# A two-layer transformer on one core: the gates of the one-hots move from VectorE to ScalarE, and the dots of the gathered experts move to later stages

## The chip, the cores and the metric

One Trainium2 chip, one of its cores. The metric is the device time of one execution in microseconds; lower is better.

## The reference, cut to what matters

The program computes one layer with a product-key mixture of experts (PEER) and then two further layers with a feed-forward part each. The change touches only PEER:

```python
def peer(h, w_query, sub_keys, expert_u, expert_v):
    q = (xt @ w_query).reshape(T, PEER_HEADS, 2, PEER_HALF)
    s = jnp.einsum('thpd,pkd->thpk', q, sub_keys)
    ...
    g = jax.nn.softmax(best, axis=-1)
    def one_block(args):
        u = expert_u[ib]
        a = jax.nn.gelu(jnp.einsum('thkd,td->thk', u, xb), approximate=False)
        w = (gb * a)
        return jnp.einsum('thk,thkd->td', w, expert_v[ib])
```

Each of 512 tokens picks 128 experts (8 heads, 16 each) out of 16384. An expert is a row of 1024 numbers in `expert_u` and one in `expert_v`. The result for a token is the sum of its experts' v rows, each weighted with its gate times gelu(u row dot token).

## The kernel before

Everything is float32. A dense product is done as three products of a high and a low half (`three`, lines 356 to 363): the weights come as chunks of 128 x 2048 in `stage` (2 buffers, loaded by SP in `load`, L309 to L313), ScalarE (ACT) copies the high half to `wH` (`split_hi`, L324), VectorE (DVE) subtracts to get the low half `wL` (`split_lo`, L329), and TensorE (PE) multiplies (L359, L362, L363). `wH` and `wL` have 4 buffers. A load waits for the DVE split of the chunk before the last; the ACT split waits until PE has begun the chunk three before.

PEER handles its tokens in two ways. The **gathered** tokens (the first 128, one per partition) fetch their experts' rows by indirect DMA on POOL (L1648) in 128 rounds of 512 KB for u and 128 for v, into 4 buffers `rows`. DVE does one dot per round for u (`row_dot`, L1218) and one weighted sum per round for v (`row_sum`, L1225). POOL issues the gather of round r once DVE has used round r-4. The **dense** tokens (the other 384) go through all experts: a u pass of 64 steps (each two units of 24 matmuls 128x384, gelu on ACT, L733, stored to `g_scratch`) and a v pass of 64 steps of 48 matmuls each. The weights of the dense tokens come from a table W: for each token a 128x128 matrix that is a product of two one-hot matrices, with the gate multiplied into one of them.

The order on each engine is written out by hand, with semaphores between the engines. The u pass has these stages:
- Steps 0 to 19, **selection**: DVE finds the top 16 of each head for the four token tiles (`tt` 0 to 3), with one `split_lo` at each of four fixed places per tile, and behind each of them, for tiles 2 and 3, some dots (`early_dots`, ROUNDS_A = 20 in all).
- Steps 20 to 43, **W build**: per step four groups of four tokens. For each group DVE makes `oneI`, `oneJ` and the gated `oneI` (`hits`, L1328, L1330, L1332; 4 buffers), PE multiplies them (`spread_four`, L1938) and ACT copies the result (`spread_copy`, L746). Four groups, a split behind the second, and 2 dots make a DVE step. A step of ACT is: `split_hi`, then for each half a gelu and two copies, then the stores.
- Steps 44 to 63, **dots stage**: per step a split and 3 dots; in the last four steps 12 dots in three steps.

Then comes the v pass. Its first operands need `peer_dve` (L1372, L1377) on DVE and `peer_act` (L790) on ACT. DVE does `peer_dve(0)` and `peer_dve(1)` behind all dots; ACT does `peer_act` ahead of the two gelus of step 63. Steps 2 to 61 of the v pass have 2 row sums each, steps 62 and 63 have 4. The last step of PE waits behind its first two matmul groups for the last row sum. SP's queue at the change from u to v is: the last u chunk, two loads of W (`wg`), `gate_load(0)` (L477), v chunks 0 and 1, `gate_load(1)`, v chunk 2, a wait for the stores of all gelus, v chunk 3 and so on.

In the loop of the W build DVE's order is:

```python
hits(4 * q + g, i)
if g == 1:
    split_lo(dve, C_PEER + W_FIRST + 2 + q, CHUNK, i, 4)
```

and on ACT `split_hi(act, C_PEER + W_FIRST + 2 + q, CHUNK, i, 4)` at the head of the same step q.

Of the kernel before, what the change touches and what calls it, by code (L numbers as in the profile page):

```python
# [12 lines left out]
ALU = mybir.AluOpType  # L13
# [68 lines left out]

W_FIRST = 20
W_END = W_FIRST + TD // 16
ROUNDS_A, ROUNDS_W, ROUNDS_C, ROUNDS_V = 20, 8, 12, ROUNDS // 16
assert ROUNDS_A + ROUNDS_W * (W_END - W_FIRST) // 4 + ROUNDS_C * (PEER_STEPS - W_END) // 4 == ROUNDS
D_ORDER = (4, 5, 6, 7, 0, 1, 2, 3)
GATE_AT = (5, 9, 13, 17)
INDEX_AT = (8, 12, 16, 18)
# [16 lines left out]
def build(nc, A, O):  # L106
    out = O.get("out")
    with ExitStack() as ctx:
# [6 lines left out]
        def sems(stage, *names):  # L115
            return {n: sem(stage + "_" + n) for n in names}
# [142 lines left out]
        def n_at(name, what):  # L259
            at = 0  # L260
            for n, tiles, split in NORMS:
# [8 lines left out]
                else:  # L270
# [10 lines left out]
        s_wo = sems("wout", "proj", "added")  # L281
        s_q = sems("query", "keys", "proj", "copied", "scores", "scopied", "top", "negbest", "gexp", "chosen",
                   "trans", "tcopied")
        s_w = sems("wbuild", "hits", "prod", "copied", "st0", "st1")
        s_u = sems("units", "a", "gelu", "st0", "st1")
        s_g = sems("rows", "tok", "copied", "at", "ld0", "ld1", "ld2", "ld3", "used", "gelu", "out")
        def row_landed(r, i=0, per=0):
# [244 lines left out]
        def _(act):  # L532
# [202 lines left out]
            def unit_store(s0, i=0):  # L735

                act.wait_ge(s_u["gelu"], 2 * s0 + 2 + 8 * i)
                act.dma_start(gd[s0 + 4 * i], ga[s0 % 2][:, :, :]).then_inc(s_u[f"st{s0 % 2}"], 16)

            def spread_copy(g0, i=0):  # L740

                par = (g0 // (TB // 4)) % 2
                if g0 % (TB // 4) == 0:
                    act.wait_ge(s_w[f"st{par}"], 16 * i)
                act.wait_ge(s_w["prod"], g0 + 1 + 16 * i)
                act.activation(wst[par][:, :, 4 * (g0 % (TB // 4)):4 * (g0 % (TB // 4)) + 4],  # L746
                               ps[:, 4 + g0 % 4, :].rearrange("p (t i) -> p i t", t=4),
                               ACT.Copy).then_inc(s_w["copied"], 1)
                if g0 % (TB // 4) == TB // 4 - 1:
                    act.wait_ge(s_w["copied"], g0 + 1 + 16 * i)  # L750
                    act.dma_start(wd[g0 // (TB // 4) + 2 * i], wst[par][:, :, :]).then_inc(s_w[f"st{par}"], 16)
# [14 lines left out]
                        gate_exp(tt)  # L766
            with act.Fori(0, (W_END - W_FIRST) // 4) as i:
                for q in range(4):
                    split_hi(act, C_PEER + W_FIRST + 2 + q, CHUNK, i, 4)
                    for m in range(2):  # L770
                        unit_gelu(W_FIRST + q, m, i)
                        for g in range(2):
                            spread_copy(4 * q + 2 * m + g, i)
                    unit_store(W_FIRST + q, i)
# [153 lines left out]
        def _(dve):  # L928
# [392 lines left out]
            def hits(g0, i=0, first=False):  # L1321

                par = g0 % 4
                if not first:
                    dve.wait_ge(s_w["prod"], g0 - 3 + 16 * i)
                def picked(r):
                    return fromsel[:, r, bass.ds(4 * g0 + 64 * i, 4)].unsqueeze(2).broadcast_to([P, 4, P])
                dve.tensor_tensor(oneI[par], iota4, picked(0), ALU.is_equal).then_inc(v_chain, 1)  # L1328
                chain.n += 1
                dve.tensor_tensor(oneJ[par], iota4, picked(1), ALU.is_equal)  # L1330
                dve.wait_ge(v_chain, chain.n + 16 * i)
                dve.tensor_tensor(oneI[par], oneI[par], picked(2), ALU.mult).then_inc(s_w["hits"], 1)  # L1332

            for q in range(4):
                for g in range(4):
                    hits(4 * q + g, first=q == 0)
                    if g == 1:
                        split_lo(dve, C_PEER + W_FIRST + 2 + q)
                for r in range(ROUNDS_W // 4):
                    row_dot(ROUNDS_A + ROUNDS_W // 4 * q + r)  # L1340
            n0 = chain.n
            with dve.Fori(1, (W_END - W_FIRST) // 4) as i:
                chain.n = n0 - 16
                for q in range(4):
                    for g in range(4):
                        hits(4 * q + g, i)
                        if g == 1:
                            split_lo(dve, C_PEER + W_FIRST + 2 + q, CHUNK, i, 4)
                    for r in range(ROUNDS_W // 4):
                        row_dot(ROUNDS_A + ROUNDS_W // 4 * q + r, i, ROUNDS_W)  # L1350
            chain.n = n0 + 16 * ((W_END - W_FIRST) // 4 - 1)
            with dve.Fori(0, (PEER_STEPS - W_END) // 4 - 1) as i:
                for q in range(4):
                    split_lo(dve, C_PEER + W_END + 2 + q, CHUNK, i, 4)
                    for r in range(ROUNDS_C * q // 4, ROUNDS_C * (q + 1) // 4):
                        row_dot(ROUNDS_A + ROUNDS_W * (W_END - W_FIRST) // 4 + r, i, ROUNDS_C)
            for q in range(4):
                split_lo(dve, C_V - 2 + q)
                for r in range(ROUNDS - ROUNDS_C + ROUNDS_C * q // 3, ROUNDS - ROUNDS_C + ROUNDS_C * (q + 1) // 3):
                    if q < 3:  # L1360
                        row_dot(r)
# [20 lines left out]
            peer_dve(0)  # L1382
            peer_dve(1)
            split_lo(dve, C_V + 2)
            split_lo(dve, C_V + 3)
            dve.wait_ge(s_g["gelu"], 1)
# [5 lines left out]
            with dve.Fori(0, PEER_STEPS // 4 - 1) as i:  # L1392
                for q in range(4):
                    peer_dve(2 + q, i)
                    for r in range(ROUNDS_V // 4):
                        row_sum(ROUNDS_V // 4 * q + r, i, ROUNDS_V)
            for s in range(PEER_STEPS - 2, PEER_STEPS):
                peer_dve(s, has_split=s + 2 < PEER_STEPS)
                for r in range(ROUNDS_V // 2):
                    row_sum(ROUNDS - ROUNDS_V + (s - PEER_STEPS + 2) * ROUNDS_V // 2 + r)  # L1400
            split_lo_at(dve, C_POOL)
            gain12 = gain1
            chain(dve.tensor_tensor(gain12[:, :], col("g_final", 0, KT), col("mix0", 0, KT), ALU.mult))
# [279 lines left out]
        def _(pe):  # L1683
# [247 lines left out]
                pe.transpose(ps[:, 4 + r, 0:P], chosen[:, r, :], tab[:, IDENT, :]).then_inc(s_q["trans"], 1)  # L1931

            def spread_four(g0, i=0, first=False):
                pe.wait_ge(s_w["hits"], g0 + 1 + 16 * i)
                if not first:
                    pe.wait_ge(s_w["copied"], g0 - 3 + 16 * i)
                for q in range(4):
                    m = pe.matmul(ps[:, 4 + g0 % 4, q * P:(q + 1) * P], oneJ[g0 % 4][:, q, :], oneI[g0 % 4][:, q, :],  # L1938
                                  start=True, stop=True)
                m.then_inc(s_w["prod"], 1)  # L1940
# [347 lines left out]
```

## Time and profile before

| | us |
|---|---|
| median of 3 runs | 3002.67 (2997.75 to 3002.9) |
| the profiled execution | 3001.21 |
| its span, first to last instruction | 2999.2 |
| PE busy, DVE busy, ACT busy, POOL busy | 2724.5, 2251.1, 1002.0, 454.6 |
| mean granted clock of TensorE | 0.954 of full |

"Busy" is the time in which an engine has an instruction under way. Matmuls overlap, so a row's mean duration of a matmul (0.34 us) is longer than the distance between two of them. Times of rows are microseconds from the start of the span.

### The profile page before, as it was taken

What the parts mean: (1) busy time and instruction counts of PE and PEld (TensorE: products, weight loads), DVE (VectorE), ACT (ScalarE), POOL (GpSimd) and SP (SyncE); (2) the same over time, 40 slices, a digit from 0 to 9 for tenths busy, and PEclk for the clock granted to TensorE, in tenths of its full rate; (3) what the DMA queues carried; (4) which work ended last, traced back from release to release, by engine and by line L of the source; (5) the groups of instructions that cost most, each with busy time, mean ns of one, the idle gap of its engine ahead of it and who ended that gap; (6) DMA issues with size and microseconds to landing.
All of it is one profiled execution on the core that took longest, in us unless ns stands there. A gap on an engine that the chain in (4) does not pass through costs nothing.

```text
span 2999.2 us, 38495 instructions
## 1 busy us (share of the span) xinstructions
PE 2724.5 (91%) x13529; PEld 2309.7 (77%) x13529; DVE 2251.1 (75%) x3533; ACT 1002.0 (33%) x1292; POOL 454.6 (15%) x307
## 2 busy tenths in 40 slices
PE   4976788997999999899999994999999987999997
PEld 2662456897999999799999992778777842788885
DVE  6467746999899976688888878777776465487877
ACT  3221434343444433233333333323323254322221
POOL 0000000013122246333333323200000000000000
PEclk8987899999999999899999997999999998999998
DMA  5234001256787899999999970232322200132321
GB/s 215 91 108 177 32 29 58 85 209 205 267 293 289 293 344 349 345 346 350 344 351 343 349 245 27 71 104 85 99 83 87 96 15 1 49 105 91 103 86 56
DMA packets 158886, 515.47 MB, mean 172 GB/s; under 512 B 11728, under 2 KB 77648, under 8 KB 127056
## 3 DMA queue, kind: packets, MB, share of 16 engines
q1 hardware_dynamic: 109696, 326.62, 31.2%
q0 software_dynamic: 36864, 134.23, 12.3%
q10 hardware_dynamic: 12240, 53.48, 4.4%
q8 instruction: 52, 0.85, 0.1%
q14 instruction: 34, 0.28, 0.0%
HBM read 461.86 MB, written 52.43 MB: 171 GB/s over the span
## 4 chain that ended last, share of the span: by engine, by line
PE 68%; DVE 18%; DMA 7%; issue 3%; ACT 2%; POOL 1%; DVEq 0%; SPq 0%; ACTq 0%
PE ps L359 20%; PE ps L363 19%; PE ps L362 19%; DMA sb_rows<-u_rows,sb_row_at 4%; PE ps L1938 3%; DVE sb_wL L329 2%; PE ps L1689 1%; DVE sb_rows L1218 1%; PE ps L2125 1%; DMA sb_ada<-w_ada_l 1%; DMA sb_stage<-w_ada_l 1%; DVE sb_stats L1589 1%; POOL sb_rows L1648 1%; DVE sb_ada_sum L1081 1%; PE ps L1872 1%
## 5 line engine op out<-in xcount | busy, mean ns | idle before, releaser
L359 PE MATMUL ps<-sb_hL,sb_wH 128*128 128x512 f32 (+1 forms) x2256 | 847.9, 376 | 93.8 <-DVE sb_hL L1441 35.0
L363 PE MATMUL ps<-sb_hH,sb_wH 128*128 128x512 f32 (+1 forms) x2256 | 828.9, 367 | 0.0
L362 PE MATMUL ps<-sb_hH,sb_wL 128*128 128x512 f32 (+1 forms) x2256 | 828.6, 367 | 0.0
L329 DVE TENSOR_TENSOR sb_wL<-sb_stage,sb_wH 128x2048 fp32r<-128x2048 f32 (+2 forms) x257 | 539.3, 2100 | 187.6 <-ACT sb_wH L324 185.1
L324 ACT ACTIVATE sb_wH<-sb_stage 128x2048 fp32r<-128x2048 f32 (+2 forms) x257 | 447.4, 1758 | 348.1 <-PE ps L359 182.6
L359 PEld LDWEIGHTS ps<-sb_hL,sb_wH 128*128 128x128 f32 x2256 | 427.6, 190 | 161.2 <-issue 69.1
L362 PEld LDWEIGHTS ps<-sb_hH,sb_wL 128*128 128x128 f32 x2256 | 427.9, 190 | 53.6 <-issue 5.8
L363 PEld LDWEIGHTS ps<-sb_hH,sb_wH 128*128 128x128 f32 x2256 | 427.2, 189 | 50.9
L359 PE MATMUL ps<-sb_waL,sb_wH 128*128 128x384 f32 x1024 | 346.9, 339 | 17.1 <-issue 14.5
L362 PE MATMUL ps<-sb_waH,sb_wL 128*128 128x384 f32 x1024 | 345.9, 338 | 0.0
L363 PE MATMUL ps<-sb_waH,sb_wH 128*128 128x384 f32 x1024 | 345.6, 338 | 0.0
L1648 POOL DMA_INDIRECT sb_rows<-u_rows,sb_row_at x128 | 197.5, 1543 | 730.4 <-DVE sb_rows L1218 370.8
L1485 DVE TENSOR_TENSOR sb_xT<-sb_xT,ps 128x512 f32<-128x512 f32 x352 | 225.9, 683 | 25.8 <-PE ps L363 25.7
L1648 POOL DMA_INDIRECT sb_rows<-v_rows,sb_row_at x128 | 190.1, 1485 | 351.3 <-DVE sb_tok L1225 326.1
L359 PEld LDWEIGHTS ps<-sb_waL,sb_wH 128*128 128x128 f32 x1024 | 193.8, 189 | 18.4 <-issue 14.8
L1218 DVE SCALAR_TENSOR_TENSOR sb_rows<-sb_rows,sb_tok 128x1024 f32<-128x1024 f32 x128 | 152.4, 1221 | 56.5 <-DMA sb_rows<-u_rows,sb_row_at 56.4
L363 PEld LDWEIGHTS ps<-sb_waH,sb_wH 128*128 128x128 f32 x1024 | 193.9, 189 | 0.0
L362 PEld LDWEIGHTS ps<-sb_waH,sb_wL 128*128 128x128 f32 x1024 | 193.9, 189 | 0.0
L1225 DVE SCALAR_TENSOR_TENSOR sb_tok<-sb_rows,sb_row_act,sb_tok 128x1024 f32<-128x1024 f32 x128 | 164.1, 1282 | 11.0 <-DMA sb_rows<-v_rows,sb_row_at 2.4
L359 PE MATMUL ps<-sb_faL,sb_wH 128*128 128x512 f32 x352 | 142.3, 404 | 15.7 <-issue 12.8
L840 ACT ACTIVATE sb_gel<-sb_gcv 128x512 f32<-128x512 f32 x44 | 27.8, 632 | 376.0 <-DVE sb_gcv L1510 375.9
L733 ACT ACTIVATE sb_ga<-ps 128x384 f32<-128x384 f32 x128 | 62.3, 490 | 233.7 <-PE ps L363 229.5
(340 smaller groups left out, 3390.9 us busy)
## 6 DMA issues: line engine op xcount, KB each, us to landing
sb_stage<-u_l SPq DMA_DIRECT2D x64, 1024.0 KB
sb_stage<-v_l SPq DMA_DIRECT2D x64, 1024.0 KB
sb_stage<-up_l SPq DMA_DIRECT2D x44, 1024.0 KB
g_scratch<-sb_ga ACTq DMA_DIRECT2D x64, 384.0 KB
w_scratch<-sb_wst ACTq DMA_DIRECT2D x12, 2048.0 KB, 9.7
sb_wg<-w_scratch SPq DMA_DIRECT2D x32, 768.0 KB
sb_scr<-g_scratch SPq DMA_DIRECT2D x64, 384.0 KB, 4.2
sb_stage<-down_l SPq DMA_DIRECT2D x44, 512.0 KB
```

What stands on the lines that cost most here:

```text
L324: act.activation(wH[k % SLOTS][:, 0:n], stage[k % STAGES][:, 0:n], ACT.Copy).then_inc(w_hi, 1)
L329: dve.tensor_tensor(wL[k % SLOTS][:, 0:n], stage[k % STAGES][:, 0:n], wH[k % SLOTS][:, 0:n], ALU.subtract).then_inc(w_split, 1)
L359: m = pe.matmul(dst, lh, rl, start=first, stop=False)
L362: pe.matmul(dst, ll, rh, start=False, stop=False)
L363: return pe.matmul(dst, lh, rh, start=False, stop=last)
L733: act.activation(ga[s0 % 2][:, m, :], ps[:, 2 * (s0 % 2) + m, 0:TD], ACT.Gelu).then_inc(s_u["gelu"], 1)
L1081: op = dve.scalar_tensor_tensor(ada_sum[:, :], w, sc[:, k:k + 1], ada_sum[:, :], ALU.mult, ALU.add)
L1218: dve.scalar_tensor_tensor(rows[r % 4][:, :], rows[r % 4][:, :], 1.0, tok[:, :], ALU.mult, ALU.mult, accum_out=column(row_act, r, i, per)) ...
L1225: dve.scalar_tensor_tensor(tok[:, :], rows[r % 4][:, :], column(row_act, r, i, per), tok[:, :], ALU.mult, ALU.add).then_inc(s_g["used"], 1)
L1485: dve.tensor_tensor(xT[:, d, :], xT[:, d, :], ps[:, 4 + d % 4, :], ALU.add).then_inc(s["added"], 1)
L1648: pool.indirect_dma_start(rows[r % 4][:, :], None, A["u_rows" if r < ROUNDS else "v_rows"], bass.IndirectOffsetOnAxis(ap=row_at[:, r % ROU ...
L1938: m = pe.matmul(ps[:, 4 + g0 % 4, q * P:(q + 1) * P], oneJ[g0 % 4][:, q, :], oneI[g0 % 4][:, q, :], start=True, stop=True)
```

## The change

The gate is no longer multiplied in by DVE. ACT multiplies it into `oneI` in place, token by token: four activations of 128x128 per group, each with a scale that is one column of `fromsel`. They stand at the head of each half step of ACT's W build: the gates of two groups, then (first half only) `split_hi`, then the gelu and the two copies. The gates wait for DVE's `oneI`; PE waits for `oneJ` and for the gates.

The 20 early dots leave the selection. The W build gets 12 rounds per four steps (3 per step) in place of 8, the dots stage keeps 12, and its last four steps have 8 (2 per step). `peer_dve(0)` and `(1)` go behind the splits of v chunks 0 and 1, ahead of the last dots; `peer_act(0)` and `(1)` go behind the stores of steps 62 and 63. In the v pass steps 2 to 5 have 0, 1, 2 and 3 row sums, steps 6 to 61 two each, the last two steps 5 each.

```diff
-ROUNDS_A, ROUNDS_W, ROUNDS_C, ROUNDS_V = 20, 8, 12, ROUNDS // 16
+ROUNDS_A, ROUNDS_B, ROUNDS_W, ROUNDS_C, ROUNDS_L, ROUNDS_V = 0, 12, 12, 12, 8, ROUNDS // 16
...
+            def gated(g0, i=0):
+                act.wait_ge(s_w["hits"], 2 * g0 + 1 + 32 * i)
+                for t in range(4):
+                    act.activation(oneI[g0 % 4][:, t, :], oneI[g0 % 4][:, t, :], ACT.Copy,
+                                   scale=fromsel[:, 2, bass.ds(4 * g0 + t + 64 * i, 1)]).then_inc(s_w["gated"], 1)
...
                 for q in range(4):
-                    split_hi(act, C_PEER + W_FIRST + 2 + q, CHUNK, i, 4)
                     for m in range(2):
+                        for g in range(2):
+                            gated(4 * q + 2 * m + g, i)
+                        if m == 0:
+                            split_hi(act, C_PEER + W_FIRST + 2 + q, CHUNK, i, 4)
                         unit_gelu(W_FIRST + q, m, i)
...
             for s in range(PEER_STEPS - 4, PEER_STEPS):
                 split_hi(act, C_PEER + s + 2)
                 for m in range(2):
-                    if s == PEER_STEPS - 1:
-                        peer_act(m)
                     unit_gelu(s, m)
                 unit_store(s)
+                if s >= PEER_STEPS - 2:
+                    peer_act(s - PEER_STEPS + 2)
...
-                dve.tensor_tensor(oneI[par], iota4, picked(0), ALU.is_equal).then_inc(v_chain, 1)
-                chain.n += 1
-                dve.tensor_tensor(oneJ[par], iota4, picked(1), ALU.is_equal)
-                dve.wait_ge(v_chain, chain.n + 16 * i)
-                dve.tensor_tensor(oneI[par], oneI[par], picked(2), ALU.mult).then_inc(s_w["hits"], 1)
+                dve.tensor_tensor(oneI[par], iota4, picked(0), ALU.is_equal).then_inc(s_w["hits"], 1)
+                dve.tensor_tensor(oneJ[par], iota4, picked(1), ALU.is_equal).then_inc(s_w["hits"], 1)
...
+            for q in range(4):
+                split_lo(dve, C_V - 2 + q)
+                if q >= 2:
+                    peer_dve(q - 2)
+                for r in range(ROUNDS_L * q // 4, ROUNDS_L * (q + 1) // 4):
+                    row_dot(ROUNDS - ROUNDS_L + r)
...
+            for q in range(4):
+                peer_dve(2 + q)
+                for r in range(q * (q - 1) // 2, q * (q + 1) // 2):
+                    row_sum(r)
...
-                for r in range(ROUNDS_V // 2):
-                    row_sum(ROUNDS - ROUNDS_V + (s - PEER_STEPS + 2) * ROUNDS_V // 2 + r)
+                for r in range(5):
+                    row_sum(ROUNDS - 5 * (PEER_STEPS - s) + r)
...
-                pe.wait_ge(s_w["hits"], g0 + 1 + 16 * i)
+                pe.wait_ge(s_w["hits"], 2 * g0 + 2 + 32 * i)
+                pe.wait_ge(s_w["gated"], 4 * g0 + 4 + 64 * i)
```

## Rows read from the trace of the kernel before

**Rows 1.** Windows: us; busy PE, PEld, DVE, ACT, POOL; clock, DMA share, GB/s.
```profile
591.50:782.80 191.30, 172.73 (x970) 170.79 (x971) 178.75 (x462) 69.80 (x81) 42.17 (x24) 0.96 0.61 215
782.80:1068.80 286.00, 286.00 (x1922) 286.00 (x1920) 279.75 (x403) 126.86 (x168) 60.34 (x47) 1.00 0.79 288
1068.80:1226.90 158.10, 158.10 (x914) 158.10 (x914) 104.52 (x128) 52.83 (x55) 91.39 (x55) 1.00 0.94 352
1226.90:1269.60 42.70, 28.05 (x147) 27.44 (x145) 25.70 (x32) 14.21 (x16) 9.97 (x8) 0.80 0.89 335
1269.60:1752.50 482.90, 482.90 (x2785) 482.61 (x2786) 392.05 (x408) 165.70 (x174) 171.47 (x117) 1.00 0.96 345
```

**Rows 2.** Timeline of PE in the selection: start, duration, idle before.
```profile
688.73 0.52 PE L359 MATMUL ps<-sb_hL,sb_wH 128*128 128x384 f32 x1 [4.87 <-DVE sb_wL L329]
...
736.15 0.69 PE L359 MATMUL ps<-sb_hL,sb_wH 128*128 128x384 f32 x1 [10.66 <-DVE sb_wL L329]
...
782.78 0.33 PE L359 MATMUL ps<-sb_hL,sb_wH 128*128 128x384 f32 x1
```

**Rows 3.** Timeline of DVE in the selection.
```profile
688.59 1.22 DVE L1218 SCALAR_TENSOR_TENSOR sb_rows<-sb_rows,sb_tok 128x1024 f32<-128x1024 f32 x1
...
689.73 1.22 DVE L1218 SCALAR_TENSOR_TENSOR sb_rows<-sb_rows,sb_tok 128x1024 f32<-128x1024 f32 x1
...
717.41 1.23 DVE L1218 SCALAR_TENSOR_TENSOR sb_rows<-sb_rows,sb_tok 128x1024 f32<-128x1024 f32 x1 [1.39 <-DMA sb_rows<-u_rows,sb_row_at]
...
733.80 2.29 DVE L329 TENSOR_TENSOR sb_wL<-sb_stage,sb_wH 128x2048 fp32r<-128x2048 f32 x1
```

**Rows 4.** Timeline of DVE in the W build.
```profile
941.84 2.28 DVE L329 TENSOR_TENSOR sb_wL<-sb_stage,sb_wH 128x2048 fp32r<-128x2048 f32 x1
944.04 0.68 DVE L1328 TENSOR_TENSOR sb_scr<-sb_tab,sb_fromsel 128x512 f32<-128x512 f32 x1
944.65 0.68 DVE L1330 TENSOR_TENSOR sb_scr<-sb_tab,sb_fromsel 128x512 f32<-128x512 f32 x1
```

**Rows 5.** Timeline of ACT at the end of a build step.
```profile
949.84 0.60 ACT L746 ACTIVATE sb_wst<-ps 128x512 f32<-128x512 f32 x1 [0.30 <-PE ps L1938]
...
951.75 1.92 ACT L324 ACTIVATE sb_wH<-sb_stage 128x2048 fp32r<-128x2048 f32 x1 [1.31 <-issue]
```

**Rows 6.** Groups of ACT by form over the span: busy, mean ns, idle before.
```profile
L324 ACT ACTIVATE sb_wH<-sb_stage 128x2048 fp32r<-128x2048 f32 x210 | 401.4, 1913 | 341.9 <-PE ps L359 182.6 <-DMA sb_stage<-u_l 70.8 <-DMA sb_stage<-v_l 41.4
L790 ACT ACTIVATE sb_waH<-sb_scr 128x384 fp32r<-128x384 f32 x128 | 60.4, 518 | 195.5 <-DVE sb_scr L1372 195.5
L545 ACT ACTIVATE sb_hH<-sb_xT,sb_vec 128x512 fp32r<-128x512 f32 x16 | 11.3, 707 | 0.0
L575 ACT ACTIVATE sb_hH<-sb_scr 128x512 fp32r<-128x512 f32 x16 | 10.1, 631 | 0.5
```

**Rows 7.** Timeline: two activations of L790, one behind the other.
```profile
1300.12 0.94 ACT L790 ACTIVATE sb_waH<-sb_scr 128x384 fp32r<-128x384 f32 x2 [2.95 <-DVE sb_scr L1372]
```

**Rows 8.** Timeline of SP, ACT and PE from the u pass to the v pass.
```profile
1207.78 15.70 SPq L477 DMA_DIRECT2D sb_scr<-g_scratch  x1
1223.52 1.09 SPq L313 DMA_DIRECT2D sb_stage<-v_l  x2
...
1233.81 1.92 ACT L324 ACTIVATE sb_wH<-sb_stage 128x2048 fp32r<-128x2048 f32 x1 [14.50 <-DMA sb_stage<-v_l]
...
1249.88 0.66 PE L359 MATMUL ps<-sb_waL,sb_wH 128*128 128x384 f32 x1 [14.46 <-issue]
...
1269.56 0.44 PE L359 MATMUL ps<-sb_waL,sb_wH 128*128 128x384 f32 x1 [0.19 <-DVE sb_waL L1377]
```

**Rows 9.** The chain that ended last: from the handover, from the end of the v pass.
```profile
1222.31 11.07 DMA sb_rows<-u_rows,sb_row_at
...
1775.85 5.76 DMA sb_rows<-v_rows,sb_row_at
```

**Rows 10.** Group of POOL in the build, 798 to 1036 us.
```profile
L1648 POOL DMA_INDIRECT sb_rows<-u_rows,sb_row_at x40 | 51.8, 1295 | 187.6 <-DVE sb_rows L1218 181.5 <-issue 6.1
```

More of the change, by code:

```diff
@@ L84 @@
 W_END = W_FIRST + TD // 16
-ROUNDS_A, ROUNDS_W, ROUNDS_C, ROUNDS_V = 20, 8, 12, ROUNDS // 16
-assert ROUNDS_A + ROUNDS_W * (W_END - W_FIRST) // 4 + ROUNDS_C * (PEER_STEPS - W_END) // 4 == ROUNDS
+ROUNDS_A, ROUNDS_B, ROUNDS_W, ROUNDS_C, ROUNDS_L, ROUNDS_V = 0, 12, 12, 12, 8, ROUNDS // 16
+FIRST_C = ROUNDS_A + ROUNDS_B + ROUNDS_W * ((W_END - W_FIRST) // 4 - 1)
+assert FIRST_C + ROUNDS_C * ((PEER_STEPS - W_END) // 4 - 1) + ROUNDS_L == ROUNDS
 D_ORDER = (4, 5, 6, 7, 0, 1, 2, 3)
@@ L283, in build @@
                    "trans", "tcopied")
-        s_w = sems("wbuild", "hits", "prod", "copied", "st0", "st1")
+        s_w = sems("wbuild", "hits", "gated", "prod", "copied", "st0", "st1")
         s_u = sems("units", "a", "gelu", "st0", "st1")
@@ L1338, in _ @@
                         split_lo(dve, C_PEER + W_FIRST + 2 + q)
-                for r in range(ROUNDS_W // 4):
-                    row_dot(ROUNDS_A + ROUNDS_W // 4 * q + r)
-            n0 = chain.n
+                for r in range(ROUNDS_B // 4):
+                    row_dot(ROUNDS_A + ROUNDS_B // 4 * q + r)
             with dve.Fori(1, (W_END - W_FIRST) // 4) as i:
-                chain.n = n0 - 16
                 for q in range(4):
@@ L1349, in _ @@
                     for r in range(ROUNDS_W // 4):
-                        row_dot(ROUNDS_A + ROUNDS_W // 4 * q + r, i, ROUNDS_W)
-            chain.n = n0 + 16 * ((W_END - W_FIRST) // 4 - 1)
+                        row_dot(ROUNDS_A + ROUNDS_B + ROUNDS_W // 4 * (q - 4) + r, i, ROUNDS_W)
             with dve.Fori(0, (PEER_STEPS - W_END) // 4 - 1) as i:
@@ L1355, in _ @@
                     for r in range(ROUNDS_C * q // 4, ROUNDS_C * (q + 1) // 4):
[L1356 to L1361, printed above, removed]
+                        row_dot(FIRST_C + r, i, ROUNDS_C)
             def peer_dve(s0, i=0, has_split=True):
@@ L1380, in _ @@
             dve.wait_ge(s_w["prod"], TD // 4)
-            peer_dve(0)
-            peer_dve(1)
+            for q in range(4):
[4 more added lines that the diff above has]
+                    row_dot(ROUNDS - ROUNDS_L + r)
             split_lo(dve, C_V + 2)
@@ L1390, in _ @@
                 chain(dve.tensor_tensor(both, tab[:, IDENT, 0:SP], tab[:, IDENT, SP:P], ALU.add))
-            with dve.Fori(0, PEER_STEPS // 4 - 1) as i:
+            for q in range(4):
+                peer_dve(2 + q)
+                for r in range(q * (q - 1) // 2, q * (q + 1) // 2):
+                    row_sum(r)
+            with dve.Fori(0, PEER_STEPS // 4 - 2) as i:
                 for q in range(4):
-                    peer_dve(2 + q, i)
+                    peer_dve(6 + q, i)
                     for r in range(ROUNDS_V // 4):
-                        row_sum(ROUNDS_V // 4 * q + r, i, ROUNDS_V)
+                        row_sum(6 + ROUNDS_V // 4 * q + r, i, ROUNDS_V)
             for s in range(PEER_STEPS - 2, PEER_STEPS):
                 peer_dve(s, has_split=s + 2 < PEER_STEPS)
-                for r in range(ROUNDS_V // 2):
-                    row_sum(ROUNDS - ROUNDS_V + (s - PEER_STEPS + 2) * ROUNDS_V // 2 + r)
+                for r in range(5):
+                    row_sum(ROUNDS - 5 * (PEER_STEPS - s) + r)
             split_lo_at(dve, C_POOL)
```

## The prediction

> **What bounds the kernel now.** I read the windows by stage first, since the change touches four stages with different limits. In the selection [rows 1] 191.3 us go by with PE busy 172.7 and DVE 178.8. PE waits there for the low half of a weight chunk, 4.87 and 10.66 us in the two longest stalls [rows 2]; DVE is the bound. In the W build PE is busy all of 286.0 us, DVE 279.8, ACT only 126.9: PE bounds at 286.0/24 = 11.92 us a step, with DVE 2% behind. The dots stage is full on PE too, at DMA share 0.94. From 1226.9 to 1269.6 PE is busy 28.1 of 42.7 us at clock 0.80, and it stands still for 14.46 us [rows 8]. The v pass is PE alone: 482.9/58 = 8.33 us a step, the length of any undisturbed step of 48 matmuls [rows 1]. So there is time to win in the selection and at the handover; the build only has something to lose.
>
> **Selection: 20 dots leave.** A dot advances DVE by 689.73 - 688.59 = 1.14 us [rows 3]. Two stand ahead of the split of chunk 11, so PE starts it at 688.73 - 2.3 = 686.4. Twelve stand ahead of the split of chunk 15, and one of them waits 1.39 us for its rows: that split ends at 733.80 + 2.29 - 13.7 - 1.4 = 721.0. PE, four steps of 8.33 and some transposes after 686.4, is there at 720.2 and starts at 721.0. The later splits come before PE, so step 20 starts at 721.0 + 41.7 + 0.1 = 762.8 in place of 782.78 [rows 2]. Part **-20.0**. Bounds: no stall at all is 591.5 + 20 x 8.33 + 0.8 = 758.9, or -23.9; a stall left with a spell at the low clock, -17.
>
> **W build: a ring through DVE and ACT.** On DVE the product of a group (0.60 us, as its neighbours advance [rows 4]) goes and one dot per step comes: 8 x 0.60 + 2.20 + 3 x 1.14 = 10.4 us of work, where it had 12 x 0.60 + 2.20 + 2 x 1.14 = 11.7. ACT's work grows by 16 gates per step. One gate: from 512 to 2048 elements an activation grows from 631 to 1913 ns [rows 6], 0.835 ns each, so 128 elements take 631 - 320 = 311; a scale from a column adds 707 - 631 = 76; two neighbours overlap by 2 x 518 - 940 = 96 [rows 7]. That makes 0.29 us per gate, 4.7 us per step, on top of 126.9/24 = 5.3. Neither engine is full. But they now wait for each other inside one step. The split of DVE waits for the split of ACT; that stands behind the gates of two groups; those wait for DVE's `oneI` of the groups, which stand behind the dots; and the dots stand behind the previous split. Once round, from DVE's split: 2.20 to the next instruction, 4 one-hots of groups 2 and 3 at 0.60 = 2.40, 3 dots = 3.42, three one-hots to the end of the next step's second `oneI` = 0.60 + 0.60 + 0.68 = 1.88, four gates of that group = 1.16 (the first group's are then just done), ACT's split 1.92, and 0.2 for two hand-overs. The ring is **13.2 us**, PE's step 11.92. PE's own path stays shorter: it gets the gates of group 3 at 5.5 us after DVE's split began and ends that group at 6.5; ACT copies and issues its stores by 8.3 (from the copy to the split it takes 951.75 - 949.84 = 1.9 [rows 5]) and has 0.5 us to spare before the next `oneI`. The first split begins 5.5 us into the stage, PE ends group 3 at 5.5 + 23 x 13.2 + 6.5 = 315.6. Part **+29.6**. Bounds: gates at no cost leave a ring of 12.0, +3; gates without overlap (0.387) delay the first group as well, ring 13.9, +46. I take 0.29, which the rows give directly. DMA has room: 4 more rounds of 0.5 MB per four steps, but steps 11% longer, so some 310 GB/s against 288, where the dots stage runs at 352 [rows 1].
>
> The Trainium skill ("ScalarE: Activation LUTs", Rules for kernel authors) wants products on VectorE, not on ScalarE. The trace agrees on the price: 0.60 us per group on DVE, 1.16 on ACT. By that rule, gates left on DVE with three dots would make DVE's step 12.8 us without a ring, and this part +22.
>
> **Dots stage.** Twelve rounds per four steps, as before: 0, covered by a PE full at 8.33. DVE's lag there is set by gathers at DMA share 0.94, unchanged.
>
> **Handover.** Before, PE begins v step 2 at 1269.56; its last u matmul ended 14.46 us ahead of 1249.88, at 1235.4 [rows 8]. Thus 34.1 us, of which 16.7 are two steps. SP stands 15.70 us at `gate_load(0)` behind the W loads; only then does it issue v chunks 0 and 1 at 1223.5, and ACT gets the first at 1233.8 [rows 8]. With 8 gathers in place of 12 I let it land at 1230 (not earlier than 1228, not later than 1233.8). Then, in before's times: splits to 1234.2, `peer_dve(0)` to 1236.5, PE begins. Behind it two dots 1238.9, split of v1 1241.1, `peer_dve(1)` 1243.3, two dots 1245.6, split of v2 1247.8. The v4 load issues only then and takes some 5 to 6 us, an estimate between the 5.76 us of a gather [rows 9] and below the 10.3 us that v chunk 0 took in a crowd [rows 8], ACT and DVE split it by 1257.7, and `peer_dve(2)` ends at 1260.0. PE would be there at 1253.2, so a wait takes the place of the old one: late next is v chunk 4. Gain 1269.6 - 1260.0 = 9.6, less 0.6 for a slow clock after the stall: **-9**. Bounds: -15 (all loads early) and -3.
>
> **End of the v pass.** Two more sums stand behind step 62. They are paced by gathers: of four buffers each frees only after a sum, and the last gather took 5.76 us from POOL's start to landing [rows 9]. The sums of the last step were done at 1782.9, just when PE wanted them. Sum 9 needs a gather issued behind sum 5, near 1781.1: it lands at 1786.9, ends at 1788.2. Part **+5.3**, bounds +2 and +9. The v pass's few earlier sums cost 0: DVE has over a microsecond free per step [rows 1].
>
> **Sum.** -20.0 + 29.6 - 9 + 5.3 = +5.9. The profiled execution took 3001.2 (span 2999.2 and 2.0 around it), so 3007.1; the median of the runs stands 1.5 above it, which I leave for the range. About 0.2%, 6 us, is what a measurement of this kernel can tell from no change; 3007 is +0.15% on the median.
>
> **The rivals.**
> 1. *The ring doesn't bind* (faster). If ACT's gates run ahead, or DVE doesn't wait at its split, PE keeps 11.92 and the build costs 0 to 3: -20 + 2 - 9 + 5 = -22, so 2980. For it: no engine is full by the sums. Against: each wait is in the code and the sum holds even with free gates. It decides below a ring of 12.4.
> 2. *Gates dearer* (slower). Each has a scale address that depends on the loop's register. At 0.39 to 0.45 a gate the ring is 13.9 to 14.4, the build +46 to +58: 3020 to 3035. Nothing in the rows shows such an instruction on ACT.
> 3. *Handover stalls as before*, since v chunk 4 and SP's queue are late anyway: the sum without -9, 3016.
> 4. *Gathers late in the build.* A call on POOL takes 1.3 us [rows 10], transfers up to 11.07 [rows 9]; the second needed one has 14.4 us from dot to dot. With calls of 2.2 us the dots wait 1.5 us, ring 14.7: 3043. Against it: DVE was 98% busy already and the dots never waited in the build. The Trainium skill ("SBUF — State Buffer", SBUF: two separate sides) says that GpSimd's descriptor writing is locked out during VectorE operations that hold the shared port; by that rule this rival would need such operations, and the 1.3 us calls under a full DVE show little of it.
>
> **How the numbers follow.** Forecast 0.48 (3000 to 3016), rival 1 0.22, rival 2 0.17, rival 3 0.09, rival 4 0.04. Faster by over 0.2% is under 2996.7: rival 1 and a little of the forecast, 0.25. Slower, over 3008.7: rivals 2 to 4 and a good third of the forecast, 0.42. The same: 0.33. Range 2981 to 3029: it leaves out half of rival 1's lower side, the dear end of rival 2 and rival 4.
>
> **What would show it.** PE's step in the build at 13.2 us with two short waits a step for ACT's gates; DVE's split waiting about 2.7 us for ACT in each step; step 20 at 763; the selection's stalls of 4.9 and 10.7 gone; v step 2 some 25 us behind the last u matmul; a PE wait of 5 us in v step 63. A build of 11.92 us per step would prove me wrong.

## The result and the profile after

The changed kernel takes 3014.6 us (median of 6 runs, 3011.8 to 3017.8), the one before beside it 3002.5 us (6 runs, 2997.8 to 3003.3). The ratio is 1.0054, with a 95% interval of 1.0042 to 1.0066. A second set of runs gave 1.0048 (1.0032 to 1.0065). So the change costs half a per cent: inside the range, but 7.6 us above the forecast of 3007, and past the 0.2% that I had called no change.

The profiled execution took 3011.8 us (span 3009.7), 10.6 us more than the one before (3001.2). The windows by stage of the kernel after, cut at the starts of the same steps as [rows 1] (us; busy PE, PEld, DVE, ACT, POOL; clock, DMA share, GB/s):

```profile
594.80:766.90 172.10, 169.62 (x969) 168.78 (x970) 155.36 (x420) 70.61 (x82) 8.53 (x4) 0.99 0.50 178
766.90:1083.00 316.10, 298.13 (x1921) 286.65 (x1920) 249.92 (x353) 228.87 (x552) 92.94 (x70) 1.00 0.81 299
1083.00:1241.20 158.20, 158.20 (x915) 158.20 (x914) 105.13 (x127) 55.07 (x57) 69.54 (x55) 1.00 0.99 372
1241.20:1272.90 31.70, 25.14 (x146) 24.82 (x144) 22.68 (x27) 12.01 (x15) 6.64 (x4) 0.95 0.85 300
1272.90:1757.20 484.30, 484.26 (x2785) 484.27 (x2786) 389.71 (x406) 165.70 (x174) 166.69 (x115) 1.00 0.96 342
```

Line by line against [rows 1]: the selection fell from 191.3 to 172.1 us. The build grew from 286.0 to 316.1 us, and no engine is full in it: PE 298.1, DVE 249.9, ACT 228.9. That is what a ring of waits looks like, as against a full engine. For PE the dots stage is as before; DMA moved 372 GB/s in it in place of 352, which comes back at the handover below. The v pass is PE alone, as before (its window is 1.4 us longer, because v step 2, right behind PE's stall, takes 10.0 us in place of 8.4).

I also took a second trace of either kernel, since one pair can't tell a change of a few us from scatter. Durations of the same pieces, from the starts of the steps on PE, in us ("the next stage" is PE's first matmul behind the experts' part, 1840.4 us in the first trace; "what follows" runs from there to PE's last feed-forward step, 30.3 us before the end of the span):

| piece | before | before, 2nd | after | after, 2nd | forecast |
|-|-|-|-|-|-|
| start of u step 0 | 591.6 | 592.6 | 594.9 | 594.1 | no change |
| selection, u steps 0 to 20 | 191.2 | 189.6 | 172.1 | 172.1 | -20.0 |
| W build, 24 steps | 286.0 | 286.0 | 316.1 | 316.4 | +29.6 |
| dots stage | 166.5 | 166.5 | 166.5 | 166.5 | 0 |
| end of u pass to v step 3 | 42.7 | 39.3 | 33.4 | 37.3 | -9 |
| v steps 3 to 60 | 474.5 | 474.3 | 474.2 | 474.2 | 0 |
| v step 60 to the next stage | 88.0 | 87.6 | 93.1 | 95.1 | +5.3 |
| what follows | 1128.4 | 1128.1 | 1129.1 | 1130.1 | 0 |

The first pair adds up to 3.3 - 19.2 + 30.1 - 9.3 - 0.3 + 5.1 + 0.7 = +10.4 (+10.5 before rounding), near the 10.6 of the two executions.

**The selection.** On PE's timeline one of the two long stalls of [rows 2] is left, and shorter; the waits of PE between 600 and 766 us name no other. The first row below is the start of u step 11, the last the start of step 20:

```profile
689.49 0.69 PE L360 MATMUL ps<-sb_hL,sb_wH 128*128 128x384 f32 x1 [2.31 <-DVE sb_wL L330]
...
766.93 0.33 PE L360 MATMUL ps<-sb_hL,sb_wH 128*128 128x384 f32 x1
```

**The build.** DVE's timeline over one turn of the ring (start, duration, idle before):

```profile
1005.32 0.69 DVE L1339 TENSOR_TENSOR sb_scr<-sb_tab,sb_fromsel 128x512 f32<-128x512 f32 x1
1005.92 0.69 DVE L1340 TENSOR_TENSOR sb_scr<-sb_tab,sb_fromsel 128x512 f32<-128x512 f32 x1
1006.52 0.69 DVE L1339 TENSOR_TENSOR sb_scr<-sb_tab,sb_fromsel 128x512 f32<-128x512 f32 x1
1007.12 0.73 DVE L1340 TENSOR_TENSOR sb_scr<-sb_tab,sb_fromsel 128x512 f32<-128x512 f32 x1
1010.45 2.29 DVE L330 TENSOR_TENSOR sb_wL<-sb_stage,sb_wH 128x2048 fp32r<-128x2048 f32 x1 [2.60 <-ACT sb_wH L325]
1012.66 0.69 DVE L1339 TENSOR_TENSOR sb_scr<-sb_tab,sb_fromsel 128x512 f32<-128x512 f32 x1
...
1015.07 1.22 DVE L1229 SCALAR_TENSOR_TENSOR sb_rows<-sb_rows,sb_tok 128x1024 f32<-128x1024 f32 x1
```

And ACT's over the same turn:

```profile
1004.09 0.60 ACT L754 ACTIVATE sb_wst<-ps 128x512 f32<-128x512 f32 x1 [0.47 <-PE ps L1945]
1004.85 0.34 ACTq L759 DMA_DIRECT2D w_scratch<-sb_wst  x1
1005.37 0.34 ACTq L739 DMA_DIRECT2D g_scratch<-sb_ga  x1
1006.14 2.48 ACT L745 ACTIVATE sb_scr<-sb_scr,sb_fromsel 128x128 f32<-128x128 f32 x8 [1.45 <-DVE sb_scr L1339]
1008.52 1.90 ACT L325 ACTIVATE sb_wH<-sb_stage 128x2048 fp32r<-128x2048 f32 x1
```

Read them together. DVE makes the first two groups from 1005.32; ACT has waited 1.45 us for the first, and gates both in one row of 8 activations. Only then, at 1008.52, may it split the chunk (1.90 us), and DVE, which has nothing else it is allowed to do, stands 2.60 us and starts its own split at 1010.45. Dots and the next one-hots are queued behind that split, so the next turn starts late too. ACT's wait and DVE's wait in one step, each for the other, are the sign of the ring. The waits between 800 and 1080 us say how often (engine, line, what it waited for: us in all, times, longest):

```profile
ACT sb_scr L745 <- DVE sb_scr L1339: 69.6, 43, 1.7
DVE sb_wL L330 <- ACT sb_wH L325: 57.9, 22, 2.7
PEld ps L1945 <- issue: 23.9, 35, 1.1
PE ps L1945 <- ACT sb_scr L745: 14.2, 19, 0.8
```

DVE stands 57.9/22 = 2.6 us per step. PE pays for it as a matmul of the spread (`spread_four`, L1945) that waits for gates, one each step, and as waits of its weight loads beside it; two of those matmuls in a row lie 1014.89 - 1001.70 = 13.19 us apart:

```profile
1001.70 2.35 PE L1945 MATMUL ps<-sb_scr 128*128 128x128 f32 x16 [0.77 <-ACT sb_scr L745]
...
1014.89 2.35 PE L1945 MATMUL ps<-sb_scr 128*128 128x128 f32 x16 [0.71 <-ACT sb_scr L745]
```

**The handover.** PE's timeline: v step 0 follows the last u matmul without a stall, where [rows 8] have 14.46 us, and the wait is now at v step 2:

```profile
1249.54 0.33 PE L360 MATMUL ps<-sb_waL,sb_wH 128*128 128x384 f32 x1
...
1272.93 0.69 PE L360 MATMUL ps<-sb_waL,sb_wH 128*128 128x384 f32 x1 [6.60 <-DVE sb_waL L1376]
```

The chain that ended last shows behind what it stands:

```profile
1249.74 0.50 ACT sb_ga L734
1250.26 4.95 DMA g_scratch<-sb_ga
1255.60 0.34 SPq L314
1256.22 0.59 SPq L478
1257.08 9.22 DMA sb_stage<-v_l
1266.41 1.92 ACT sb_wH L325
...
1270.63 0.56 DVE sb_scr L1371
1271.30 0.53 ACT sb_waH L801
1271.85 1.04 DVE sb_waL L1376 x2
```

The last gelu of the u pass is stored (4.95 us); SP waits for that store before it issues v chunk 3, a gate load, and then v chunk 4, which takes 9.22 us. From the last u matmul to v step 2 this is 23.4 us, of which PE needs 16.7 for two steps.

A second way to v chunk 4 was nearly as long: its load also waits for DVE's split of v chunk 2, and that ended at 1254.44 + 2.29 = 1256.73, only 0.35 us before the issue. And the DMA engines were full all the time that the chunk took (DMA share 1.01):

```profile
1254.44 2.29 DVE L330 TENSOR_TENSOR sb_wL<-sb_stage,sb_wH 128x2048 fp32r<-128x2048 f32 x1
```

```profile
1257.08:1266.30 9.22, 9.22 (x54) 8.94 (x52) 2.58 (x3) 2.11 (x2) 0.46 (x1) 1.00 1.01 406
```

**The end of the v pass.** The chain again:

```profile
1782.93 1.29 DVE sb_tok L1236
1784.22 0.26 issue
1784.48 5.84 DMA sb_rows<-v_rows,sb_row_at
1790.35 1.29 DVE sb_tok L1236
1791.69 0.71 PE ps L1986 x2
```

A sum frees a buffer, the last gather starts behind it and takes 5.84 us, the last sum follows, and only then does PE's matmul of the gathered tokens (L1986) run; among the waits it has 4.4 us for that sum.

### The profile page after: what moved, and what is told of

Read it like the earlier page. It is cut to its first block, busy times and chain, and to the rows that moved or that the text cites. A ratio compares the mean times of both kernels' runs of the same rounds, so it can differ in the third digit from the quotient of the medians.

```text
span 3009.7 us, 39199 instructions
## 1 busy us (share of the span) xinstructions
PE 2738.6 (91%) x13529; PEld 2310.9 (77%) x13529; DVE 2197.5 (73%) x3437; ACT 1104.8 (37%) x1676; POOL 426.5 (14%) x307
## 3 DMA queue, kind: packets, MB, share of 16 engines
q0 software_dynamic: 36864, 134.23, 12.2%
## 4 chain that ended last, share of the span: by engine, by line
PE 67%; DVE 17%; DMA 8%; issue 3%; ACT 3%; POOL 1%; DVEq 0%; SPq 0%; ACTq 0%
PE ps L360 20%; PE ps L364 20%; PE ps L363 20%; DMA sb_rows<-u_rows,sb_row_at 5%; DVE sb_wL L330 2%; PE ps L1695 1%; PE ps L2132 1%; DMA sb_ada<-w_ada_l 1%; DMA sb_stage<-w_ada_l 1%; DVE sb_stats L1595 1%; PE ps L1878 1%; DVE sb_rows L1229 1%; DVE sb_ada_sum L1092 1%; ACT sb_wH L325 1%; DVE sb_scr L1339 1%
## 5 line engine op out<-in xcount | busy, mean ns | idle before, releaser
L1654 POOL DMA_INDIRECT sb_rows<-u_rows,sb_row_at x128 | 171.0, 1336 | 754.9 <-DVE sb_rows L1229 390.9
L1229 DVE SCALAR_TENSOR_TENSOR sb_rows<-sb_rows,sb_tok 128x1024 f32<-128x1024 f32 x128 | 152.1, 1223 | 19.7 <-DMA sb_rows<-u_rows,sb_row_at 19.3
L745 ACT ACTIVATE sb_scr<-sb_scr,sb_fromsel 128x128 f32<-128x128 f32 x384 | 118.8, 390 | 76.7 <-DVE sb_scr L1339 76.0
```

Source lines behind the costliest of these rows:

```text
L745: act.activation(oneI[g0 % 4][:, t, :], oneI[g0 % 4][:, t, :], ACT.Copy, scale=fromsel[:, 2, bass.ds(4 * g0 + t + 64 * i, 1)]).then_inc(s_ ...
L1229: dve.scalar_tensor_tensor(rows[r % 4][:, :], rows[r % 4][:, :], 1.0, tok[:, :], ALU.mult, ALU.mult, accum_out=column(row_act, r, i, per)) ...
L1654: pool.indirect_dma_start(rows[r % 4][:, :], None, A["u_rows" if r < ROUNDS else "v_rows"], bass.IndirectOffsetOnAxis(ap=row_at[:, r % ROU ...
```

## The experiments

The first four runs shared 23 runs of the kernel before (median 2998.3 us). The first two take the ring apart.

**Without the gates.** The gate's product is left out of W here, everything else is as after.

```diff
-                for t in range(4):
-                    act.activation(oneI[g0 % 4][:, t, :], oneI[g0 % 4][:, t, :], ACT.Copy,
-                                   scale=fromsel[:, 2, bass.ds(4 * g0 + t + 64 * i, 1)]).then_inc(s_w["gated"], 1)
...
-                pe.wait_ge(s_w["gated"], 4 * g0 + 4 + 64 * i)
```

> The changed kernel without the gates on ScalarE: the multiplication by the gate is left out altogether, so W holds plain pairs; ScalarE still waits for VectorE's one-hots at the same place. Ring theory: the step of the W build is the way once round from VectorE's split over the dots, the next one-hots and ScalarE's split; it falls from 13.2 by four gates (1.2 us) to 12.0 us, the build from 316 to 288, the total by 28 us to some 2986. Rival 'ScalarE is simply full' (gates cost 4.7 us a step of work): the step falls to TensorE's own 11.92 and the waits of VectorE at its split vanish. Rival 'three dots wait for rows': the step stays at 13.2.

It took 2989.1 us, 0.9964 (0.9953 to 0.9976) of the kernel before. The build's window, and its waits between 800 and 1040 us:

```profile
767.20:1054.10 286.90, 286.90 (x1921) 286.54 (x1920) 249.22 (x351) 121.20 (x168) 92.26 (x69) 1.00 0.88 328
```

```profile
ACT sb_wH L325 <- DVE sb_scr L1336: 57.7, 20, 3.5
...
DVE sb_wL L330 <- ACT sb_wH L325: 29.3, 20, 1.6
```

PE is full again. ACT still waits for DVE and DVE for ACT, 29.3/20 = 1.5 us a step, but one turn is no longer than PE's 11.92 us. This wait didn't vanish, as it should have if ACT had only been full. The build is 29.2 us shorter than with the gates; the handover of this trace took 42.8 us, though its code there is that of after, and gave 9.4 of them back. So the gates' time is what lifts the ring over PE; it doesn't yet tell whether that is because ACT has too much work, or because the work stands in the ring. The next run does.

**The same gates, with DVE's split two groups later.** ACT's work is the same, only what DVE's split stands behind is changed (in both loops):

```diff
-                    if g == 1:
+                    if g == 3:
                         split_lo
```

> The changed kernel with VectorE's low split in the W build behind the fourth group of a step in place of the second; nothing else moves and no work goes. Ring theory: the four one-hots of groups 2 and 3 (2.4 us) leave the ring, which becomes 10.8 us, shorter than TensorE's 11.92; the build falls from 316 to 287 and the total by 29 us, to some 2985. Rival 'ScalarE is full' or 'the gates reach TensorE late': ScalarE has the same work in the same order, so the step stays near 13.2 and the total near 3014. Rival 'dots wait for rows': the same, 13.2.

It took 2984.2 us, 0.9953 (0.9935 to 0.9971). The build's window, and its waits between 800 and 1040 us:

```profile
766.80:1054.10 287.30, 286.49 (x1921) 285.99 (x1921) 251.07 (x356) 231.68 (x552) 94.63 (x71) 1.00 0.89 329
```

```profile
DVE sb_wL L330 <- ACT sb_wH L325: 28.0, 20, 4.1
...
ACT sb_scr L745 <- DVE sb_scr L1339: 11.2, 10, 2.9
```

ACT is as busy as after the change (231.7 us against 228.9) and the build is 28.8 us shorter. That refutes "ACT has too much work". DVE's waits at its split fall from 57.9 us in 22 steps to 28.0 in 20, ACT's waits for the one-hots of L1339 from 69.6 us in 43 waits to 11.2 in 10, and what is left lies beside a PE that is full. The ring is shown, and one changed place undoes it. With the build at PE's own pace the whole is 0.5% faster than before.

**The gates on DVE again, with three dots a step.** This is the other way to give the build more dots.

```diff
-                        for g in range(2):
-                            gated(4 * q + 2 * m + g, i)
...
+                dve.tensor_tensor(oneI[par], oneI[par], picked(2), ALU.mult).then_inc(s_w["hits"], 1)
```

> The changed kernel with the gates back on VectorE (one product of 128x512 per group) and its new rounds kept: 3 dots per step in the W build. No ring, since ScalarE no longer waits for one-hots; VectorE's own work is 12 x 0.60 + 2.20 + 3 x 1.14 = 12.8 us a step, so the build takes 308 us in place of 316 and the total falls by 8 to some 3006. Were the third dot hidden in the build, the step would be 11.92 and the total 2985; were moving the gates a gain in itself, the total would be above 3014.

It took 3009.5 us, 1.0035 (1.0022 to 1.0049). The build's window:

```profile
767.00:1074.90 307.90, 292.92 (x1921) 286.78 (x1921) 304.52 (x449) 126.97 (x168) 93.51 (x69) 1.00 0.84 307
```

DVE is busy 304.5 of 307.9 us: 12.83 us a step, as its sum of durations said. The total is 3.5 us above the 3006 expected; the handover of this trace took 39.5 us. By the build alone that is 8.2 us better than the change as made and 20.6 us worse than gates on ACT with the split moved. The rule I had cited from the Trainium skill ("ScalarE: Activation LUTs", Rules for kernel authors: products to VectorE) is right of the price here, 0.60 us a group against 1.24 us on ACT (8 gates, two groups, in 2.48 us). For this stage, with three dots a step, the product is better on ACT once the split is moved, as DVE is the engine that is full.

**Sums of the v pass, evenly.** Two in each of steps 2 to 61 and four in each of the last two, in place of five:

```diff
-                for r in range(q * (q - 1) // 2, q * (q + 1) // 2):
+                for r in range(2 * q, 2 * q + 2):
...
-                for r in range(5):
-                    row_sum(ROUNDS - 5 * (PEER_STEPS - s) + r)
+                for r in range(4):
+                    row_sum(ROUNDS - 4 * (PEER_STEPS - s) + r)
```

> The changed kernel with two row sums in every step 2 to 61 of the v pass and four in each of the last two, as before the change. Theory: the two sums more behind step 61 cost 5.5 us at the end of the v pass, since each sum there waits for a gather; the total falls by 5.5 us to some 3009, and TensorE's wait in v step 63 goes. Rival 'the end of the v pass is set by the load of the last chunks': no change. Rival: two sums already in v step 2 make the handover longer, and what is won at the end is lost there: no change either, but v step 3 begins 3 us later or more.

It took 3006.7 us, 1.0029 (1.0019 to 1.0038). From v step 60 to the next stage it takes 87.8 us in place of 93.1, the time of before, and in its chain the last sum is done at 1786.83, so that PE has no wait for it:

```profile
1785.55 1.28 DVE sb_tok L1236
```

The handover, which these sums touch too, stayed at 33.5 us. So the one sum more in each of the last two steps is the whole of that term, and the fewer sums at the start bought nothing that this trace shows.

The next four runs shared 7 runs of the kernel before (3001.1 us).

**Both repairs in one,** the late split and the even sums.

> The changed kernel with both undoings that won by themselves: VectorE's low split in the W build behind the fourth group, and even row sums. Ring and gather theories together: the parts lie in different stages and add, build 287, end of the v pass 5.3 us shorter; against the kernel before that is the -14 us of the late split and -5.3, some -19 us, ratio 0.9935. Rival: the end of the v pass was only late because something else was early, and the parts don't add: ratio 0.995.

2980.0 us, 0.9933 (0.9916 to 0.9949), against after's 1.005: 21 us less than before, where the two parts let expect 19. In its own trace the build takes 287.5 us, and from the start of v step 63 to the last matmul of the v pass it is 10.1 us in place of 16.3, without a wait for the last sum. Steps 60 to 62 were 2.6 us slower here than in after, with a wait of 3.7 us for DVE's operands in this stretch, so not all of that arrives. It beats both kernels.

**Of the two rearrangements at the handover, the one that was made.** This kernel has the old order of `peer_dve` and `peer_act`, with 8 dots in the last four steps as after:

```diff
-                if q >= 2:
-                    peer_dve(q - 2)
-                for r in range(ROUNDS_L * q // 4, ROUNDS_L * (q + 1) // 4):
-                    row_dot(ROUNDS - ROUNDS_L + r)
+                for r in range(ROUNDS_L * q // 3, ROUNDS_L * (q + 1) // 3):
+                    if q < 3:
+                        row_dot(ROUNDS - ROUNDS_L + r)
+            peer_dve(0)
+            peer_dve(1)
```

> As e5_late_even, with the first operands of the v pass where they were before the change: VectorE's behind all dots, ScalarE's ahead of the gelus of step 63; the last four steps of the u pass keep 8 dots. If the moved operands made the handover 9 us shorter, v step 3 begins 9 us later after the last u matmul than in e5_late_even and the total rises by 9. If the fewer gathers did it and v chunk 4 is what comes last, v step 0 begins some 4 us later but v step 3 at most 1.5 us, and the total rises by no more than 1.5.

2977.4 us, 0.9923 (0.9906 to 0.9940), not slower than its twin with the new order (0.9933), and the handover took 34.2 us against 38.1 there. The difference of 3.9 us goes with the scatter that the next part tells of: against the traces of the new order that came through as early as this one (33.4, 33.5 and 34.0 us) the old order is 0.2 to 0.8 us longer, inside the 1.5 us expected. The part of the change that puts the v pass's first operands ahead of the last dots gains nothing near 9 us.

**SP loads v chunk 3 ahead of its wait for the stores of the u pass,** since the chain of after runs through that wait:

```diff
             load(sp, C_V + 2, A["v_l"][2])
+            load(sp, C_V + 3, A["v_l"][3])
             for par in range(2):
                 sp.wait_ge(s_u[f"st{par}"], 16 * (PEER_STEPS // 2))
```

> As e5_late_even, with SyncE's load of v chunk 3 issued ahead of the wait for the last gelu's store; the first round of that loop is written out. Theory: v step 2 waits for v chunk 4, whose load (9.2 us in the changed kernel) shares the DMA engines with that of chunk 3 issued 1.5 us ahead of it; with chunk 3 five us earlier chunk 4 lands some 3 us earlier, and v step 3 begins 3 us sooner after the last u matmul. Rival: chunk 4 is bound by its own issue behind the split of chunk 2 and by the gathers: no change (within 1 us).

2978.7 us, 0.9928 (0.9912 to 0.9945), which is the same as without it (0.9933). In its trace the handover is 41.5 us, PE stands 5.09 us ahead of v step 0, and the load of v chunk 4 stands behind DVE's split of chunk 2, which ended at 1236.08, the load's issue being at 1236.09. The edit doesn't touch that wait; it is the rival's. The expected 3 us didn't show.

**The same with the split of v chunk 2 ahead of the last two dots:**

```diff
+                if q == 3:
+                    split_lo(dve, C_V + 2)
                 for r in range(ROUNDS_L * q // 4, ROUNDS_L * (q + 1) // 4):
                     row_dot(ROUNDS - ROUNDS_L + r)
-            split_lo(dve, C_V + 2)
```

> As e6_v3_first, with VectorE's split of v chunk 2 ahead of the last two dots (2.3 us). Theory: the load of v chunk 4 waits for that split, so chunk 4 and v step 2 come 2.3 us earlier than in e6_v3_first. Rival: ScalarE's high half of chunk 2 or the transfer itself is last: no change.

2978.4 us, 0.9932 (0.9915 to 0.9949), handover 37.0 us. Inconclusive: intervals of four runs each are wider than what is sought.

The last three shared 20 runs of the kernel before (2999.0 us). Two repeat the kernels of the pair, for the scatter of their pieces (the table above), the third does one part of the change alone.

> The changed kernel once more, for a second trace. The stages with a fixed limit come back the same: selection 172, W build 316, dots 166.5, v steps 3 to 60 at 474.2. The way from the last u matmul to v step 3 was 33.4 us; kernels that are the same up to that point gave 34.0 and 38.1, so I expect 33 to 39 here. If it stays within 1 us of 33.4, the differences between those kernels are the kernels' own.

> The kernel before once more, for a second trace. Selection 191, W build 286.0. The way from the last u matmul to v step 3 was 42.7 us; if it scatters as in the changed kernels it lies between 39 and 47 here, and the 9 us that the change won there is partly chance. If it is within 1 us of 42.7, the gain is the change's.

3013.9 us (ratio 1.0048, 1.0032 to 1.0065) for the changed kernel, 2999.4 us (1.0000, 0.9989 to 1.0012) for the one before. Same code, other handovers: 33.4 and 37.3, 42.7 and 39.3 us, both inside what I expected of scatter. In the second trace of after the chain no longer runs through the store, but through DVE's work on v chunks 0, 1 and 2, the way that the prediction had summed:

```profile
1231.04 13.31 DMA sb_stage<-v_l
...
1259.58 2.21 DVE sb_wL L330
...
1261.95 8.00 DMA sb_stage<-v_l
```

v chunk 0 landed at 1244.35 there, 5.0 us ahead of the last u matmul's end at 1249.3 (10.7 us ahead in the first trace); the split of chunk 2 ended at 1261.79, and the load of chunk 4 followed at once. The second trace of before has its stall at the same place as [rows 8], but 3.5 us shorter:

```profile
1245.66 0.66 PE L359 MATMUL ps<-sb_waL,sb_wH 128*128 128x384 f32 x1 [10.91 <-issue]
```

**The kernel before with 8 dots in the last four steps,** the four that leave them going back to the selection:

```diff
-ROUNDS_A, ROUNDS_W, ROUNDS_C, ROUNDS_V = 20, 8, 12, ROUNDS // 16
+ROUNDS_A, ROUNDS_W, ROUNDS_C, ROUNDS_L, ROUNDS_V = 24, 8, 12, 8, ROUNDS // 16
```

> The kernel before with 8 in place of 12 dots in the last four steps of the u pass, and 24 in place of 20 in the selection; nothing else moves, the first operands of the v pass stay behind all dots. If fewer gathers make the handover shorter, the way from the last u matmul to v step 3 falls from 42.7 to some 35 to 38; if it is the moved operands of the changed kernel, it stays at 42.7. The selection grows by four dots, 4 to 5 us. The total: 3 us less than before, or 4 more by the rival.

3005.9 us, 1.0027 (1.0016 to 1.0039): slower by 7 us where I had expected a small gain. Its selection took 195.9 us, 4.7 and 6.4 more than the two traces of before; four dots of 1.14 us are 4.6. The handover took 36.3 us, 6.4 and 3.0 less, with a stall of 6.12 us ahead of v step 0:

```profile
1249.40 0.66 PE L359 MATMUL ps<-sb_waL,sb_wH 128*128 128x384 f32 x1 [6.12 <-issue]
```

Against the first trace of before its pieces sum to +3.2 us (u step 0 starts 3.1 later), against the second to +8.2. The dots cost their full price where they go, in a stage that DVE bounds. The handover is shorter than in either trace of before and inside the 35 to 38 us expected with fewer gathers, but it is one trace, against a scatter of 3.4 us between the two of before.

## Why the prediction was right and wrong

**Selection, -20.0: right.** Measured -19.2 in the pair, -18.3 over both pairs. PE's 10.66 us stall is gone and u step 11 has 2.31 us of its 4.87 left; I had let both go but the little at step 15. Step 20 began 172.05 us behind step 0, where I had 171.3.

**W build, +29.6: right, and by the mechanism named.** Measured +30.1 and +30.4. The ring summed to 13.2 us, the steps take 13.19. Each term can be checked in the two timelines: from DVE's split to the next instruction 1012.66 - 1010.45 = 2.21 (2.20), four one-hots 2.41 (2.40), from the first one-hot of the next step to the start of ACT's split 1008.52 - 1005.32 = 3.20, where 1.88 and 1.16 make 3.04, ACT's split and the handing over 1010.45 - 1008.52 = 1.93 (2.12). The gate, 0.29 us by rows of other shapes, is (1008.52 - 1006.14)/8 = 0.30. The three dots take 1018.50 - 1015.07 = 3.43 (3.42). I wrote two waits of PE a step; there is one of its matmuls, of 0.7 to 0.8 us, and a wait of its weight loads of up to 1.1 us put down to "issue". The late split shows the ring and refutes its rival, a full ACT; rivals 1, 2 and 4 fell. Two side sums were off without bearing on the part: 288 GB/s over 11.92 us and one round of 0.52 MB more make 300 GB/s over 13.2 us, not 310 (measured 299), and rival 2's lower end sums to 3023, not 3020.

**Dots stage, 0: right for PE.** What the stage hands on differs, though: DVE's waits for gathered rows in it came to 52.4 and 50.1 us in the two traces of before and to 19.3 and 47.7 us in the two of after.

**Handover, -9: too much, and the -9.3 of the first pair was luck.** The seven traces whose code there is that of after took 33.4, 37.3, 42.8, 34.0, 33.5, 39.5 and 38.1 us, 36.9 in the mean; the two of before 42.7 and 39.3, or 41.0. That makes some -4 us, between scatters of 9 and 3; over the two pairs it is -5.7. I read one trace of before as if its 14.46 us stall were a property of the code; the second has 10.91.

The wait that I named behind v chunk 4, DVE's split of v chunk 2, was right: the chain of six of those seven traces runs through it. Only in the first trace of after did the last store hold the load, and it issued 0.35 us behind the end of that split. What failed are two sizes. I let the chunk take 5 to 6 us; it took 8.0 to 9.5 us in the seven. And I let its load issue 12.4 us behind the last u matmul; it issued 7.2 to 17.0 us behind (7.4 in the first trace, 12.7 in the second). The two errors nearly cancel in the first trace, which is why v step 2 came 23.4 us behind the last u matmul, where I had 24.6; in the second it came 27.3 us behind. "Late next is v chunk 4" was right.

The scatter comes from further back than I had looked. In the four traces with a handover of 33.4 to 34.2 us (after, the late split, the even sums, the old order) DVE had waited 19.3 to 31.5 us in all for gathered rows in the dots stage, and v chunk 0 landed 10.7 to 12.5 us ahead of the last u matmul's end. In the nine others, kernels before and after alike, with 36.3 to 42.8 us, it had waited 41.3 to 52.4 us. DMA moved 367 to 373 GB/s over the dots stage in the four, 354 to 365 in the nine. A DVE that comes late out of the dots stage splits late, so SP loads late, and the handover is long. That is a regularity of thirteen traces beside waits that the code has, not an experiment; why the rows came sooner in four of them stays open.

The new place of the operands isn't what gains: the old order gave 34.2 us. The kernels with 8 dots at the end lie lower on average than those with 12, which speaks for the four gathers less, but their worst (42.8) is above before's 42.7, so it isn't shown.

**End of the v pass, +5.3: right.** +5.1 in the pair, +7.6 in the second; the even sums give back 5.3. The last sum ended 5.5 us behind the start of v step 63 (1791.6 - 1786.1).

**The sum.** From +5.9 to +10.5 in the pair is 4.6 us: 3.3 come from the start of u step 0, 0.8 from the selection, 0.7 from what follows the pass, 0.5 from the build, less 0.3 at the handover and 0.4 in the v pass and its end. The 3.3 us come from code that the change doesn't touch: 2.8 of them arise between 329 and 440 us, in attention, where the window from 308 to 420 us has a granted clock of 0.90 before and 0.87 after (0.88 and 0.87 in the second traces). Step 0 of the u pass starts between 591.6 and 594.7 us in the three traces whose code up to there is that of before, and between 590.6 and 594.9 in the ten with that of after. Over both pairs the sum is +16.3, of which the handover's missing 3.3 us, 2.4 of that start, 1.7 of the selection and 1.3 of what follows make up the most over my 5.9. The medians say +12.1 and +14.5.

**The chances.** "Slower" had the most, 0.42, and came. My point lay 1.7 us inside "the same", and one doubtful term, the handover, was enough to carry it over. By my own words (rivals 2 to 4 and "a good third of the forecast") "slower" should have had 0.46; 0.42 counts only a quarter of the forecast.

## What to carry to other kernels

When work moves to an engine with room, follow one turn of the waits, not only the sums: two engines with a fifth or more of their time free held a stage 10% above the bound, because each waited for the other inside one step, and moving one instruction behind two more took that away at no cost. Where filler work that waits for gathers is dealt out over stages, give the last steps ahead of an end the least, since the last gather starts only behind a freed buffer and is waited for in full there (5.84 us here). For the steps ahead of a handover the same is likely, but not shown here. And take a second trace of the same kernel before believing a gain of a few us at a handover.

## What the runs showed that I had not expected

The handover scattered by 3.9 and 3.4 us between two executions of one kernel, and by 9.4 us among the seven traces with the same code there, more than any edit I made there moved it; how long DVE waited for rows in the dots stage tells which traces were quick. In the thirteen traces SP stood 11.8 to 15.7 us in the issue of the first gate load, in the kernels with 8 dots at the end (12.2 to 14.4) hardly less than in the two traces with 12 (11.8 and 15.7). In after, with the loads of v chunks 0 and 1 behind it, as in [rows 8]:

```profile
1215.31 12.76 SPq L478 DMA_DIRECT2D sb_scr<-g_scratch  x1
1228.11 2.37 SPq L314 DMA_DIRECT2D sb_stage<-v_l  x2
```

I had expected fewer gathers to free SP earlier; its time in that issue isn't what they shorten. And the v chunk that took 9.22 us lies in a window whose DMA share is 0.85, but over its own 9.22 us the share was 1.01: the mean of a stretch hid the crowd in it.
